# Weight rows in HBM with 1 KB between them, and each block of eight rows 1 KB off a multiple of 16 KB, in an encoder block on eight cores

**Trace summary.** The page is one execution under the profiler, slowest core; times in us unless marked ns, Lnnn a source line. Parts: engine busy times, 40 slices in busy tenths (PEclk is TensorE's granted clock), DMA queues, the critical chain, the costliest instruction groups (busy, mean ns, idle before and its releaser), DMA issues.

```text
span 236.4 us, 2990 instructions; the slowest of 8 cores (233.3 to 236.4 us)
## 1 busy us (share of the span) xinstructions
PE 214.2 (91%) x1319; PEld 120.9 (51%) x1319; DVE 29.9 (13%) x65; ACT 33.6 (14%) x83; POOL 7.7 (3%) x24
## 2 busy tenths in 40 slices
PE   1989999999999999999999969599999999996762
PEld 0368865588754533543333222455555565774541
DVE  0520144001142002000001230300000000000003
ACT  4110400100160112131010000103112112300001
POOL 1000106000000000000000000100000000000000
PEclk9999988888888888888888888668888899999999
DMA  6999999999999999999999999999999999999921
GB/s 196 305 317 353 352 327 335 349 338 349 349 335 344 341 345 344 338 338 349 333 347 338 349 330 349 344 345 335 335 347 330 334 342 341 353 341 320 270 80 44
DMA packets 7806, 75.74 MB, mean 320 GB/s; under 512 B 1137, under 2 KB 1393, under 8 KB 2673
## 3 DMA queue, kind: packets, MB, share of 16 engines
q1 hardware_dynamic: 7424, 75.37, 94.1%
q10 hardware_dynamic: 370, 0.19, 0.3%
HBM read 75.29 MB, written 0.26 MB: 320 GB/s over the span
## 4 chain that ended last, share of the span: by engine, by line
PE 81%; DMA 14%; DVE 3%; ACT 0%; issue 0%; POOL 0%; ACTq 0%; SPq 0%; DVEq 0%
PE z L534 46%; DMA slots<-in_weights 12%; PE u L588 7%; PE s L597 7%; PE z L547 6%; PE t L579 3%; PE s L641 2%; DMA row_in<-in_row 2%; PE u L616 1%; PE s L748 1%; PE u L710 1%; PE s L668 1%; PE t L609 1%; PE s L624 1%; DVE x_own L494 1%; PE t L611 1%
## 5 line engine op out<-in xcount | busy, mean ns | idle before, releaser
L534 PE MATMUL z<-slots,hT 128*64 128x256 f32 x352 | 47.8, 433 | 0.6 <-DVE hT L507 0.6
L534 PE MATMUL z<-slots,xT 128*64 128x512 f32 (+1 forms) x160 | 39.6, 650 | 0.0
L534 PEld LDWEIGHTS z<-slots,hT 128*64 128x64 f32 x352 | 27.4, 155 | 17.5 <-issue 4.0
L748 PE MATMUL s<-slots,fT 128*64 128x128 f32 (+1 forms) x176 | 18.6, 330 | 6.3 <-DMA slots<-in_weights 6.3
L534 PEld LDWEIGHTS z<-slots,xT 128*64 128x64 f32 x160 | 12.4, 156 | 21.8 <-issue 20.3
L748 PEld LDWEIGHTS s<-slots,fT 128*64 128x64 f32 x176 | 12.1, 136 | 11.2 <-issue 5.2
L588 PE MATMUL u<-memT,slots 128*128 128x256 f32 x64 | 17.3, 438 | 0.0
L597 PE MATMUL s<-slots,memT 128*128 128x512 f32 x32 | 17.3, 703 | 0.0
L588 PEld LDWEIGHTS u<-memT,slots 128*128 128x128 f32 x64 | 14.0, 222 | 3.4 <-issue 1.0
L547 PE MATMUL z<-slots,xT 128*128 128x256 f32 x48 | 13.6, 451 | 0.8 <-DVE xT L383 0.8
L547 PEld LDWEIGHTS z<-slots,xT 128*128 128x128 f32 x48 | 10.9, 232 | 3.2 <-DVE xT L383 1.2
(11 more groups left out here) (142 smaller groups left out, 134.2 us busy)
## 6 DMA issues: line engine op xcount, KB each, us to landing
slots<-in_weights SPq DMA_DIRECT2D x28, 2048.0 KB, 26.0
slots<-in_weights SPq DMA_DIRECT2D x11, 1024.0 KB, 30.1
slots<-in_weights SPq DMA_DIRECT2D x4, 512.0 KB, 29.0
mem_rows<-in_mem SPq DMA_DIRECT2D x1, 1024.0 KB, 20.0
slots<-in_weights SPq DMA_DIRECT2D x3, 256.0 KB, 24.2
x_rows<-in_x SPq DMA_DIRECT2D x1, 512.0 KB, 3.7
map_w<-in_w_map SPq DMA_DIRECT2D x1, 256.0 KB, 25.6
slots<-in_weights SPq DMA_DIRECT2D x2, 128.0 KB, 18.3
```

What stands on the lines that cost most here:

```text
L534: ins = pe.matmul(dst[CHUNK * b:CHUNK * b + CHUNK, :], rows, w[:, at + size * b:at + size * b + size], start=first, stop=last)
L748: ins = pe.matmul(down_bank(lo, hi)[CHUNK * b:CHUNK * b + CHUNK, :], fT[:, j, :], w[:, at + apart * b:at + apart * b + hi - lo], start=(j ...
```

**Old kernel.**

- time, median of 3 runs: 238.66 us (237.95 to 239.18)
- time of the profiled execution: 238.21 us
- its span, slowest core (core 5): 236.4 us; the eight cores 233.3 to 236.4 us
- TensorE (PE) busy: 214.2 us, 91% of the span
- VectorE, ScalarE, GpSimd busy: 29.9, 33.6, 7.7 us
- bytes moved by DMA: 75.74 MB in 7806 packets, 320 GB/s over the span
- SP's queue, which carries the weights: 7424 packets, 75.37 MB, 94.1% of 16 DMA engines
- a 2 MB weight load, issue to landing (median): 26.0 us

**Reference program.**

```python
h = rms_norm(x, norm_mix_pre)
qa, ka, va, qx, pin, gl = split(h @ w_in)
ya = window_attention(qa, ka, va, rel_bias, sinks) @ w_branch_a
yx = memory_attention(qx, *split(rms_norm(mem, norm_mem) @ w_mem_kv)) @ w_branch_x
yp = multiscale_pool(pin, w_pool_map, pool_scale) @ w_branch_p
g = sigmoid(gl)                                   # three gates of 1024
x = x + rms_norm((g0*ya + g1*yx + g2*yp) @ w_out, norm_mix_post)
h = rms_norm(x, norm_ffn_pre)                     # D_FF = 2816
x = x + rms_norm((silu(h @ w_ffn_gate) * (h @ w_ffn_up)) @ w_ffn_down, norm_ffn_post)
```

**Patch.** The host packs the weights into a flat array with gaps. For each load (a run of 1 or 2 pieces) the 128 rows are laid out as 16 blocks of 8 rows. Within a block, a row starts n x 8192 + 1024 bytes after the one before (n pieces in the run). Each block starts 9 x 16384 + 1024 bytes after the one before (runs of two), or 5 x 16384 + 1024 bytes (runs of one). Each run starts on a multiple of 16384 bytes. The loads read through the matching access pattern. Their bytes, order, destinations and waits are as before, and the three pieces loaded in column parts stay packed.

```diff
+SKEW = 256
+FAR = {1: 5 * 4096 + SKEW, 2: 9 * 4096 + SKEW}
+PLACE, end = {}, 0
+for first, n in RUNS:
+    PLACE[first] = end
+    end += -(-16 * FAR[n] // 4096) * 4096
+for first in PARTS:
+    PLACE[first] = end
+    end += P * PIECE
+WEIGHT_FLOATS = end
...
-                rows = weights[P * first:P * (first + n), :].rearrange("(p n) c -> p (n c)", n=n)
+
+                begin, far, near = PLACE[first], FAR[n], n * PIECE + SKEW
+                rows = weights[begin:begin + 16 * far].rearrange("(a x) -> a x", a=16)[:, 0:8 * near]
+                rows = rows.rearrange("a (b c) -> a b c", b=8)[:, :, 0:n * PIECE]
                 sp.dma_start(slots[:, at:at + n, :].rearrange("p n c -> p (n c)"), rows).then_inc(slot_in[at], 16)
...
-                    sp.dma_start(raw[p % SLOTS][:, cols], weights[P * p:P * p + P, cols]).then_inc(part_in[p, i], 16)
+                    rows = weights[PLACE[p]:PLACE[p] + P * PIECE].rearrange("(p c) -> p c", p=P)
+                    sp.dma_start(raw[p % SLOTS][:, cols], rows[:, cols]).then_inc(part_in[p, i], 16)
...
-    runs = [np.stack(out[first:first + n], axis=1).reshape(P * n, PIECE) for first, n in RUNS]
-    return np.ascontiguousarray(np.concatenate(runs + out[WHOLE:]))
+    flat = np.zeros(WEIGHT_FLOATS, np.float32)
+    for first, n in RUNS:
+        rows = np.stack(out[first:first + n], axis=1).reshape(16, 8, n * PIECE)
+        far, near = FAR[n], n * PIECE + SKEW
+        space = flat[PLACE[first]:PLACE[first] + 16 * far].reshape(16, far)[:, :8 * near].reshape(16, 8, near)
+        space[:, :, :n * PIECE] = rows
+        flat[PLACE[first]:PLACE[first] + 16 * far].reshape(16, far)[:, :8 * near] = space.reshape(16, 8 * near)
+    for first in PARTS:
+        flat[PLACE[first]:PLACE[first] + P * PIECE] = out[first].ravel()
+    return flat
```

**Effect.** New time over old: 1.4605, so slower.

The changed kernel takes 349.25 us (median of 6 runs, 346.56 to 351.07) where the kernel before takes 238.73 us (237.95 to 239.19). The ratio, estimated from the runs, is 1.4605, with a 95% interval from 1.4559 to 1.4651 (the two medians alone give 1.463). The change costs 110.5 us.

The account below looks back on a forecast made before the run. The prediction took the weight stream as the bound, with TensorE close behind. From 238.7 us it took off 2.8 us (0.013 x 215 us), all out of the 6.3 us of waits, giving 235.9 us, between 232.4 and 240.5 us.

Parts of the forecast that it names:

- The stream sets the end, and what it loses is lost whole: Weight stream through the last load: a slower stream costs its whole delay at the end; a faster one saves about 6.3 us.
- The other half of this step: TensorE's waits for weights in the down projection: a faster stream can take off at most about 6.3 us.
- It moves only the addresses: Weight loads: the change removes no byte, load or wait and only moves addresses; no cost was given for this.
- The gain from addresses: Weight stream, some 215 us: steadier rate expected to gain about 1.3%, 2.8 us; faster by over 0.5% had chance 0.52.
- the swings of the rate: Slices with full engines vary from 327 to 353 GB/s; a steady 353 would be 3%, about 6.5 us.
- Its likeliest way to slower: Weight loads: gaps break long contiguous reads, stream falls 1.5%, last load 3.2 us later, 241.9 us; slower had chance 0.22.
- The upper end of its range: Whole kernel: slowest time in the predicted range, 240.5 us, against 238.7 us for no change.

**Why the prediction was wrong.**

The prediction held that the weight stream sets the end, that the change moves only addresses, and that these would make the stream about 1.3% faster: 235.9 us. The measured time is 349.25 us. The main cause is that the change also altered the shape in which each load names its rows, and with that shape the weight stream ran at some 220 GB/s instead of some 340.

**The stream sets the end, and what it loses is lost whole: right.** The last load lands 112.2 us later (340.15 against 227.94 us), and the time is 110.5 us longer. TensorE had 6.3 us of waits for weights in the kernel before and now waits 92.9 us for them in the two lines that wait most. The other half of this step, that a faster stream could gain at most those 6.3 us, was not tested, and it hangs on the clock: the 6.3 us were read on a core where TensorE's granted clock was 0.86, and in the same execution another core, at 0.94, waited 22.5 us.

**"It moves only the addresses": this step failed.** The block distance can't be written as 128 rows at one pitch, so the load's source became 16 blocks of 8 rows of one or two pieces. The prediction put the price of that at nothing by leaving it out. The shape, and not the gaps, is the cause of the measured time. With the rows packed without any gap and only ordered so that they must be named as 16 blocks of 8, the kernel took 354.13 us at 215 GB/s. With the 1 KB gaps kept and the rows named as 128 at one pitch, it took 238.64 us at 342 GB/s. Bytes, packets and their sizes are the same before and after (7806 packets, 75.74 MB); the median 16 KB packet went from 0.674 to 1.227 us.

**How the shape costs this.** What is shown is that the time of a packet depends on the partitions that a load goes to. Loads to 64 partitions at a time, packed and in one dimension, are as slow (349.64 us, 1.219 us for a 16 KB packet), while the same loads cut by columns, with all 128 partitions in each (and packets of half the size), took 241.67 us. Each of these two kernels ran once, but they lie 108 us apart. With only 8 engines at work (loads to 32 partitions, as 8 blocks of 4 rows) a 16 KB packet took 0.611 us, and the 8 carried 214 GB/s, as much as 16 did in the slow kernels, those with 16 blocks of 8 rows or with 64 partitions at a time (214 to 222 GB/s in their middle stretches). So there 16 engines get what 8 can use, and each packet takes twice the 0.611 us. That the 16 blocks of 8 rows cost the same because they, too, deal the partitions out to the engines in another way than 128 rows do is an inference: no trace here records which partition an engine wrote.

The Trainium skill, page DMA: Bandwidth & Descriptors, section The descriptor swizzle, says that a transfer to 128 partitions is dealt out so that each engine writes the partitions of one port of SBUF. Its section Where 436 GB/s comes from counts 16 ports at 435 GB/s; by it 8 of them carry 218 GB/s at most (estimate). The slow kernels' 214 to 222 GB/s lie near that and in part above it. That two engines meet at one port is thus an inference from the rate, and the next paragraph has a run that speaks against its simplest form.

**What stays open.** The simplest form of that inference, that engines meet because all of them write to the same half of the partitions at the same time, did not hold. With the two halves on two queues at once the rate was 212 to 228 GB/s from 10 to 40 us, and 233 GB/s from 50 to 75 us, where one queue gave 218. With 8 engines put half a load behind the others it was 215 GB/s from 60 to 100 us, and the engines did not fall back into step: on the profiled core the 16 landings that the trace records for each half came in two groups of eight, 4.1 to 5.0 us apart, for as long as the paired loads ran. So the limit does not depend on whether the two groups write the same half at a moment. It may lie between engines of one group, or in something that is tied to an engine and not to the moment; no run here tells which.

**The gain from addresses: wrong in size and sign.** The prediction took 1.3%, or 2.8 us, from the swings of the rate between 327 and 353 GB/s. With the gaps alone the ratio to the kernel before is 1.0034 (1.0007 to 1.0062), a loss of 0.8 us (0.0034 x 237.75 us), and the slices still swing between 322 and 357 GB/s. Its likeliest way to slower, gaps that break up long contiguous stretches at 1.5% of the stream, was too large as well, for gaps. The upper end of its range, 240.5 us, is not worked out from any number and lies below the 241.9 us that it gives for this way.

**What to carry to other kernels.**

A new memory layout for a load has two parts, its addresses and the shape of the access pattern that names them: compare the patterns of the loads before and after, dimension by dimension. Keep 128 partitions as one outermost dimension on both sides; here one pitch for all 128 rows was at least 110 us faster than 16 blocks of 8 rows, with gaps and without. When the DMA share stays at 1.0 and the rate falls at equal packets and sizes, engines that are busy may only be waiting: let half of them do the work. Here 8 engines carried 214 GB/s where 16 carried some 220, so the limit lay not in the single engine. Loads to halves of the partitions and loads by halves of the columns, from the same packed memory, then showed that the destination made the difference and not the memory.

**What the runs showed of the hardware that was not expected.**

- With loads named as 16 blocks of 8 rows, or sent to 64 partitions at a time, 16 engines took 1.2 us for each packet of 16 KB. With loads to 32 partitions that only 8 engines carried, a packet took 0.611 us: half of the engines gave nearly the same stream (214 GB/s).
- Loads to 64 of the 128 partitions ran at 216 to 220 GB/s, and a second queue for the other 64 hardly helped (212 to 228 GB/s from 10 to 40 us, and 233 against 218 from 50 to 75 us).
- Engines that were put half a load apart once stayed so, 4.1 to 5.0 us by their landings on the profiled core, and their packets were no faster for it (1.258 us).
- A gap of 1 KB behind each row of 8 or 16 KB, in loads of 1 and 2 MB, changed the time by 0.1% to 0.6%.
